# TensorE repeats a product of the identity in the wait for the gathered expert rows and behind the first four turns

### What is the reference?

```python
def first_block(...):
    ...
    x = layer_norm(alpha * x + g_f * hier_moe(x * (1.0 + sc_f) + sh_f, p), ln2_g[l], ln2_b[l])
    return x

def second_block(x, norm_mix, w_in, ...):
    h = x
    u = rmsnorm(h, norm_mix[i]) @ w_in[i]
    u_pool, u_ssm = u[..., :D_POOL], u[..., D_POOL:]
    ...
```

### Which lines change?

A helper repeats one product of constants: `ident` as the stationary operand and `ident`, read four times over, as the moving one, so 512 columns, written to bank 0 of `ps` with no sum kept. TensorE makes 68 of them behind its last product of the experts, and six behind each of turns 0 to 3. Nobody reads their output: bank 0 is written anew by the projection behind turn 4. `after(eng, "moe")` waits for TensorE's own last product of the experts.

```diff
+        def pe_repeated(eng, bank, n):
+            for _ in range(n):
+                eng.matmul(ps[:, bank, :], ident[:, :], bc(ident[:, :], 1, 4), start=True, stop=True)
...
         def pe_second(eng):
 
+            after(eng, "moe")
+            pe_repeated(eng, 0, 68)
             for t in range(LT):
                 pe_turn_tile(eng, t, xr[t % 2], lambda t: eng.wait_ge(s_xr, t + 1), LT)
+                if t < 4:
+                    pe_repeated(eng, 0, 6)
                 if t >= 4:
                     if t == 4:
                         eng.wait_ge(s_hm, LT + 4)
```

### Where does the old version spend its time?

One profiled execution on the slowest core, in us unless ns is written; L12 is line 12 of the kernel. 1 busy time (PEld: TensorE's weight loads), 2 busy tenths in 40 slices (PEclk: granted clock), 3 DMA queues, 4 the chain that ended last, 5 costly groups with the idle time before them and its releaser, 6 DMA issues. The chain is left out here.

```text
span 2934.3 us, 31641 instructions
## 1 busy us (share of the span) xinstructions
PE 2765.0 (94%) x11363; PEld 1624.6 (55%) x11363; DVE 1839.1 (63%) x2654; ACT 764.5 (26%) x1656; POOL 1320.3 (45%) x1135
## 2 busy tenths in 40 slices
PE   7998999999999999999959996798898999999999
PEld 4554554444444444444534442467447888886885
DVE  3655886546677777565655432646558778776784
ACT  2213854611233333400221112512122111111002
POOL 1212884000277777810022001754219999995440
PEclk9999999999999999999969998799999999999999
DMA  7001331100200000020167896301211223227332
GB/s 291 22 0 50 88 101 61 72 1 0 86 1 1 1 1 1 1 73 7 72 230 312 355 386 230 123 0 58 100 72 51 80 101 108 88 82 290 119 134 81
DMA packets 151803, 288.30 MB, mean 98 GB/s; under 512 B 26680, under 2 KB 82656, under 8 KB 141792
## 3 DMA queue, kind: packets, MB, share of 16 engines
q1 hardware_dynamic: 141120, 256.71, 24.4%
q0 software_dynamic: 5760, 16.78, 1.9%
q10 hardware_dynamic: 4768, 12.79, 1.1%
HBM read 262.39 MB, written 50.08 MB: 106 GB/s over the span
## 5 line engine op out<-in xcount | busy, mean ns | idle before, releaser
L1828 POOL TENSOR_TENSOR arena_b<-arena_b 128x512 f32<-128x512 f32 x234 | 292.8, 1289 | 214.7 <-ACT arena_b L1804 214.7
L1836 DVE TENSOR_REDUCE arena_d<-ps 128x1 f32<-128x512 f32 (+1 forms) x384 | 212.2, 596 | 145.7 <-PE ps L1705 142.9
L1804 ACT ACTIVATE arena_b<-ps 128x512 f32<-128x512 f32 x266 | 144.3, 594 | 159.8 <-PE ps L1742 159.8
L1705 PE MATMUL ps<-arena_d,arena_a 64*128 64x512 f32 (+1 forms) x768 | 169.8, 523 | 0.1
L1443 PE MATMUL ps<-ring,arena_b 128*128 128x512 f32 (+1 forms) x384 | 169.1, 588 | 0.0
L1736 PE MATMUL ps<-arena_a,arena_d 64*128 64x512 f32 x640 | 168.5, 600 | 0.0
L2578 PE MATMUL ps<-ring,arena_a 128*128 128x512 f32 (+1 forms) x352 | 143.9, 602 | 3.4 <-ACT arena_a L2626 3.4
L1755 PE MATMUL ps<-arena_b,arena_d 128*64 128x512 f32 x532 | 123.2, 595 | 0.0
L4371 DVE TENSOR_TENSOR arena_d<-arena_d,arena_t 128x1024 f32<-128x1024 f32 x66 | 116.0, 1758 | 6.0
L1443 PEld LDWEIGHTS ps<-ring,arena_b 128*128 128x128 f32 x384 | 70.2, 190 | 83.7 <-issue 83.3
L1983 PE MATMUL ps<-ring,arena_c 128*128 128x512 f32 x256 | 112.2, 601 | 0.0
(11 more groups left out here) (759 smaller groups left out, 6389.6 us busy)
## 6 DMA issues: line engine op xcount, KB each, us to landing
ring<-in_w_gate SPq DMA_DIRECT2D x33, 1024.0 KB, 5.5
ring<-in_w_up SPq DMA_DIRECT2D x33, 1024.0 KB, 8.0
ring<-in_w_down SPq DMA_DIRECT2D x24, 1024.0 KB, 10.2
ring<-in_w_in SPq DMA_DIRECT2D x10, 2048.0 KB, 11.5
ring<-in_w_mod SPq DMA_DIRECT2D x32, 512.0 KB, 3.8
x_dram<-arena_b SPq DMA_DIRECT2D x24, 512.0 KB, 2.7
yslots<-arena_a ACTq DMA_DIRECT2D x24, 512.0 KB, 4.9
arena_a<-hl_dram SPq DMA_DIRECT2D x11, 1024.0 KB, 6.2
```

Of the source, the lines that this page charges most:

```text
L1705: eng.matmul(ps[:, shared("s", u), 0:k1 - k0], qT[rows, pr, q0:q0 + P], kT[rows, pr // 2, k0:k1], start=True, stop=True).then_inc(s_S, 1)
L1804: eng.activation(prT[n % NPR], ps[:, shared("c", n), :], ACT.Exp).then_inc(s_ex, 1)
L1828: eng.tensor_tensor(acc, first, prT[n % NPR], ALU.add).then_inc(s_pa, 1)
L1836: eng.tensor_reduce(mx3[j % 2][:, t, e, piece:piece + 1], ps[:, shared("s", u), 0:k1 - k0], AX.X, ALU.max).then_inc(s_mx, 1)
```

### What were the times without the change?

| | |
|---|---|
| median of 3 runs | 2935.27 us |
| the profiled execution, its own time | 2936.25 us |
| its span | 2934.3 us |
| TensorE busy | 2765.0 us, 94% |
| VectorE, ScalarE, GpSimd busy | 1839.1, 764.5, 1320.3 us |
| mean granted TensorE clock | 0.973 |
| TensorE's waits for `xr` (L2116 behind L2767) from 1770 to 2000 us | 44.6 us, 5 waits, the longest 31.5 us |

### Did it help?

Change in run time: +1.0%.

The changed kernel takes 2965.36 us (median; 2963.3 to 2967.34) against 2935.27 us before (2931.93 to 2936.98; five runs of each): ratio 1.0101, 95% interval 1.0090 to 1.0113. That is 30 us or 1% slower. The profiled execution has a span of 2961.4 us, 27.1 more than before.

The account below looks back on a forecast made before the run. TensorE waits for others until turn 4, then is itself the chain. Turn 0 27 us late plus 3.1 over turns 1 to 4, less 1.6 given back, leaves 28.5 us: 2963.8, predicted as 2963.5 us, range 2958 to 2968.

Parts of the forecast that it names:

- way to the other side: Repeats before turn 0: one 0.43 us record each, 68 in 29.2 us, fit the waits; about 2929 us; faster chance 0.05.
- lateness forecast: Behind turn 4 and first projection group: turn 4 30.1 us late, 1.6 given back, 28.5 left, all reaching the end.
- some 6 us: Turns 0 to 4 and first projection group: clock's gain if every turn took 0.87 not 1.97 us, group 6.87 not 7.35.

### Why was the prediction right?

The forecast was 2963.5 us, slower; 2965.36 was measured.

**Main cause.** The repeats take more of TensorE's time than there was to fill. The 68 products behind the last expert product took 58.63 us in a wait of 31.5, and turn 0 stands behind them in TensorE's queue: ScalarE had its data ready 28 us before it started. Turn 0 started 27.2 us late. With half the number, 34 and 3, the kernel took 2931.9 us, 0.14% faster than before; with the 68 alone and nothing behind the turns it took 2963.44, and with the six behind each of turns 0 to 3 alone 2938.84. So the block of 68 is the loss, and its length is the reason.

**The price of one product.** The prediction read it from other products: eight float32 matmuls of 512 columns make 16 records and take 6.87 us, so one takes 0.86 us, and a product with the identity also leaves two records. The trace after shows 136 records in 58.63 us, 0.862 us for one product. The Trainium skill, page "FP8 and Floating Point Precision", section "TensorE Precision Notes", says that true FP32 takes four passes through the array; an estimate from that, four times 512 columns at 2.4 GHz, is 0.853 us, and the trace agrees. Had someone counted one record (0.43 us) as the product, 68 would have looked like 29.2 us and just filled the wait. The prediction's way to the other side, a faster kernel of about 2929 us, rested on this. With 68 and 6 products of 256 columns instead of 512, a product does cost 0.43 us, and that kernel took 2935.4 us, ratio 0.9995 (0.9985 to 1.0004).

**Nothing catches up.** The prediction said that ScalarE copies turn 0 before it writes the next `xr`, so its and VectorE's work stands still. ScalarE waited 27.4 us for turn 0, and in the 20 us from 1840 to 1860 VectorE, ScalarE and GpSimd had no busy time. A wait for TensorE's result in the middle of ScalarE's fixed order turned TensorE's delay into everyone's. In the full change this added nothing of its own, as TensorE had no pause from the repeats to the projection. With the 68 alone it is what kept the loss: TensorE waited 3.28 us for ScalarE again ahead of each of turns 1 to 4, and of the 27.2 us 26.6 were left behind the first projection group.

**The groups behind the turns.** Six repeats and a turn were predicted to take 6.02 us in place of the 5.25 from turn to turn before, and took 6.02. The lateness forecast behind the first projection group, 28.5 us, was 29.2 at its start and 28.8 at its end. From there to the end of the span the changed kernel took 1.5 us more than before, so all of it reached the end.

**What the low clock costs.** The change can only win back the low clock, and the prediction put that at some 6 us: five turns of 0.87 instead of 1.97 us and 0.5 us in the first group. In the full change, where no turn waits, the durations are right: turns took 0.87 us and the group 6.87. The 6 us are too many. Where the repeats fit, with 34 and 3, a turn behind a wait took 1.09 us, and the gain was 3.8 us in the stretch and 4.1 in all. Of the 3.8, 0.7 is an earlier turn 0, and the run with nothing in the wait had that too. Shorter turns would bring the pace from 5.25 to 4.15 us only if nothing else took longer. Before, ScalarE waited 0.6 us a turn for TensorE, so its own steps take 4.65 us a tile, and VectorE's took 4.69 in the run with 34 and 3, where three turns came 4.7 us apart and the last 5.1. In the full change this error touches nothing, since only turn 4 and the first group could give anything back there.

**The range** of 2958 to 2968 us held the time; the difference to the forecast, 1.9 us, is less than the spread of the runs of either kernel.

### What carries over to other kernels?

Size filler work by the time between two real products of the same type and width, not by one record: a float32 matmul of 512 columns is two records of 0.43 us. Filler must end before its wait does. Here too much cost 27 us and the right amount brought 4, and where the next work is in the middle of another engine's order, an overrun stops every engine.

The gain of a higher clock ends at the next limit of the loop. Here the trace of before told it: ScalarE, full otherwise, waited 0.6 us a round for the turns, so turns that are 1.1 us shorter could take no more than 0.6 us off a round.

### What did the runs show of the hardware?

- With the 68 alone, the clock that they had held was lost in the first pause. After 58.6 us of uninterrupted repeats at a granted clock of 1.00 came one turn of 0.87 us and a pause of 3.28 us; the next turns ran at 0.50 (1.2 GHz) and took 1.97 us each. With 34 in the wait and three products in each gap, which left pauses of 1.0 to 1.4 us, it stayed at 1.00. The Trainium skill, page "TensorE: Matmul & The Clock Gate", Part 1, calls the throttled clock the default state, which activity releases. The traces agree: with nothing in the wait the clock was 0.50 from 1820 to 1840 us, and it was 1.00 again from 1842 us, within the first six repeats behind turn 0.
- The low clock was left soon: with no product in the wait, turn 0 took 1.94 us, the first six repeats behind it 6.17 us and the next six 5.15, so the rise cost about 1.0 us in the repeats.
- Repeats on the identity into one and the same PSUM bank run at the pace of real products: 0.862 us against 6.87 / 8 = 0.859. No slowing of the gathers beside them could be seen: the DMA share was 1.04, 1.04 and 1.05 in the three stretches of 10 us from 1820 with repeats, and 0.98, 1.05 and 1.05 before, where the gathers began 4.2 us later.
